# Second copies of rates, keys and excited keys for the next head pair, and a new order of the pair's stages in an RWKV mixer

## What was changed

Rates, keys and excited keys get a second copy, taken in turn by even and odd pairs (`KDS`, `AS`, `lanes` with a pair index), and so does the output sum (`YS`). With that the next pair's stages can be evicted before this pair's turns are read, and the table of woven stages is rewritten: the square, sums and root of the keys, the first lora products, the decays and most exponentials stand in the front, seven VectorE stages stand in the level loop, and the last scalings, the turn of the second direction's excited keys (tok 4) and the output of the pair before stand behind the loop. The waits for PSUM banks are derived from the table (`bank_holders`, `banks_free`) instead of written by hand, the sums of the keys go to PSUM bank 6 instead of 4, and the semaphore of the preparation is split in several.

```diff
-    at = {("M", 0): [("tok", 0), ("step", 1)], ("N", 0): [("tok", 1), ("step", 2)],
-          ("I", 0): [("step", 3)], ("M", 1): [("tok", 2), ("step", 4)],
-          ("N", 1): [("tok", 3), ("step", 5)], ("I", 1): [("square", 0), ("tok", 4), ("bonus", 0), ("step", 6)],
-          ("M", 2): [("sums", 0), ("step", 7)], ("N", 2): [("small", 0), ("root", 0), ("step", 8)],
-          ("I", 2): [("lora", 0), ("step", 9)], ("K", 0): [("lora", 1), ("step", 10)],
-          ("K", 1): [("spread", 0)], ("K", 2): [("lora", 2), ("ystate", 0), ("lora", 3), ("ysum", 0), ("decay", 0)],
-          ("Z", 0): [("power", 0)], ("Z", 1): [("power", 1)], ("Z", 2): [("decay", 1)],
-          ("Z", 3): [("power", 2), ("keys", 0)], ("Z", 4): [("power", 3), ("keys", 1)], ("Z", 5): [("ksum", 0)],
-          ("Z", 6): [("alpha", 0)], ("Z", 7): [("tilde", 0), ("alpha", 1)], ("Z", 8): [("tilde", 2)], ("Z", 9): [("tilde", 4)],
-          ("Z", 10): [("tilde", 3)], ("Z", 11): [("tilde", 1)], ("Z", 12): [("tilde", 6)], ("Z", 13): [("tilde", 5)],
-          ("F", 0): [("ymean", 0)], ("F", 1): [("ycentre", 0)], ("F", 2): [("tilde", 7)], ("E", 1): [("yvar", 0)],
-          ("E", 2): [("gsmall", 0)], ("P", 0): [("groot", 0)], ("P", 1): [("yspread", 0)],
-          ("B", 1): [("yout", 0)], ("P", 2): [("yout", 1)], ("B", 2): [("yout", 2)]}
+    at = {("M", 0): [("square", 0), ("step", 1), ("lora", 0)], ("N", 0): [("sums", 0), ("step", 2), ("small", 0)],
+          ("I", 0): [("root", 0)], ("M", 1): [("step", 3), ("tok", 0)], ("N", 1): [("step", 4)],
+          ("I", 1): [("lora", 1), ("step", 5), ("decay", 0), ("step", 6)], ("M", 2): [("tok", 1), ("step", 7)],
+          ("N", 2): [("tok", 2), ("power", 0), ("step", 8)], ("I", 2): [("tok", 3), ("decay", 1)],
+          ("K", 0): [("power", 1), ("lora", 2), ("step", 9), ("bonus", 0)],
+          ("K", 1): [("step", 10), ("spread", 0), ("ystate", 0), ("ysum", 0), ("tilde", 1)],
+          ("K", 2): [("power", 2), ("lora", 3), ("keys", 0)], ("Z", 1): [("keys", 1)], ("Z", 2): [("power", 3)],
+          ("Z", 4): [("ksum", 0)], ("Z", 6): [("tilde", 4)], ("Z", 8): [("alpha", 0)], ("Z", 10): [("tilde", 3)],
+          ("Z", 12): [("tilde", 0)], ("Z", 14): [("alpha", 1)], ("F", 0): [("tok", 4)], ("F", 1): [("ymean", 0)],
+          ("F", 2): [("ycentre", 0)], ("E", 1): [("tilde", 2)], ("E", 2): [("yvar", 0), ("gsmall", 0)],
+          ("P", 0): [("tilde", 6)], ("B", 0): [("tilde", 7)], ("P", 1): [("tilde", 5)], ("B", 1): [("groot", 0)],
+          ("P", 2): [("yspread", 0)], ("B", 2): [("yout", 0)], ("Y", 0): [("yout", 1), ("yout", 2)]}
...
-        KD, A = sb("wkv_kd", [P, 2, T0]), sb("wkv_a", [P, 2, T0])
-        PAIRED = sb("wkv_exc_rho", [P, 2 * (T0 + 2 * SEQ) + 2 * T0 - SEQ - CTX - CHUNK])
-        lanes = PAIRED[:, 0:2 * (T0 + 2 * SEQ)].rearrange("p (d t) -> p d t", d=2)
-        EXC, RHO = lanes[:, :, SEQ:SEQ + T0], (lanes[:, :, 0:SEQ], lanes[:, :, SEQ + T0:])
+        KDS, AS = sb("wkv_kd", [P, 2, 2, T0]), sb("wkv_a", [P, 2, 2, T0])
+        PAIRED = sb("wkv_rho_exc", [P, 4 * (SEQ + T0) + 3 * CHUNK])
+        lanes = PAIRED[:, 0:4 * (SEQ + T0)].rearrange("p (k d t) -> p k d t", k=2, d=2)
...
-        RP, Y0 = sb("wkv_rho_state", [P, 2, SEQ]), sb("wkv_y", [P, SEQ])
+        RP, YS = sb("wkv_rho_state", [P, 2, SEQ]), sb("wkv_y", [P, 2, SEQ])
...
-        SQ, CSQ = KK, RP[:, 0, :]
+        SQ, CSQ = KK, ROOTS[:, :]
...
                     if name == "tok":
+                        banks_free(k, name, n)
+                        EXC, A, KD = pair(k)
...
-                        if q:
-                            pe.wait_ge(*(prep_kept(q, 1), lora_kept(q, 2), prep_kept(q, 2), lora_kept(q, 6))[n])
+                        banks_free(k, name, n)
...
-                        pe.wait_ge(*(turn_kept(k, 6) if q else lora_kept(q, LORAS)))
+                        banks_free(k, name, n)
                         for t in range(tiles):
-                            last = nc.tensor.matmul(ps[:, 4, 2 * t:2 * t + 2], SQ[:, t * P:(t + 1) * P], core.head_sum[:, 0:P:HEAD],
+                            last = nc.tensor.matmul(ps[:, 6, 2 * t:2 * t + 2], SQ[:, t * P:(t + 1) * P], core.head_sum[:, 0:P:HEAD],
                                                     start=True, stop=True)
...
-                        if k >= 1:
-                            dve.wait_ge(pair_done.sem, pair_done.base + k)
-                        last = nc.vector.tensor_copy(Y0[:, :].rearrange("p (t o c) -> p o t c", o=2, c=CHUNK),
+                        if k >= 2:
+                            dve.wait_ge(pair_done.sem, pair_done.base + k - 1)
+                        last = nc.vector.tensor_copy(YS[:, k % 2, :].rearrange("p (t o c) -> p o t c", o=2, c=CHUNK),
                                                      half_pair(name, i).rearrange("p o (t c) -> p o t c", c=CHUNK))
...
-                        if n == (7 if q else FIRST_TILDES[-1]):
+                        if n == (LAST_TILDE if q else FIRST_TILDES[-1]):
                             ins.then_inc(tilded.sem, 1)
```

More of the change, by code:

```diff
@@ L2194, in by_vector, with turn_stage @@
         return ring_v.sem, ring_v.base + n_v * k + kept_v[name, i]
-    TURN, BONUS, PREPS = 6, 11, 12
     TURNS = ("V", "A0"), ("A1", "KD0"), ("KD1",), ("EXC0",), ("EXC1",)
     TURNED = sum(TURNS, ())
[L2199 to L2204, removed]
+    order = [stage for name, i, _ in jobs for stage in weave.get((name, i), ())]
+    PREP_ORDER = [stage for stage in order if stage[0] in ("sums", "lora", "spread")]
+    FIRST_ORDER = [stage for stage in first if stage[0] in ("sums", "lora", "spread")]
+    TURN_ORDER = [stage for stage in order if stage[0] in ("tok", "bonus")]
+    LAST_TILDE = [n for what, n in order if what == "tilde"][-1]
     def prep_stage(q, name, n):
-        return prep_job(q, (PREP_ORDER if q else FIRST_ORDER).index((name, n)))
+        return prep_done.sem, prep_done.base + len(PREP_ORDER) * q + (PREP_ORDER if q else FIRST_ORDER).index((name, n)) + 1
+    def turn_stage(k, name, n):
+        return turn_done.sem, turn_done.base + len(TURN_ORDER) * k + TURN_ORDER.index((name, n)) + 1
     def level_kept(signals, k, i):
@@ L2213, in lora_kept, with turn_kept, bonus_kept, banks_of @@
     def lora_kept(q, n):
-        return prep_s.sem, prep_s.base + PREP_S * q + n
-    def turn_kept(k, n):
-        return prep_s.sem, prep_s.base + PREP_S * k + LORAS + n + 1
+        return lora_s.sem, lora_s.base + 8 * q + n
+    def turn_kept(k, what):
+        return turn_s.sem, turn_s.base + len(TURNED) * k + TURNED.index(what) + 1
     def prep_kept(q, n):
-        return prep_v.sem, prep_v.base + PREP_V * q + n
+        return prep_v.sem, prep_v.base + 2 * q + n
+    def bonus_kept(k):
+        return bonus_v.sem, bonus_v.base + k + 1
     def lora_bank(q, n):
         return 2 * n if q == 0 else 4
+    def banks_of(k, name, n):
+        if name == "lora":
+            return lora_bank(k + 1, n), lora_bank(k + 1, n) + 1
+        if name == "tok":
+            return (4, 5, 6) if len(TURNS[n]) == 2 else (4, 5)
+        return {"bonus": (6,), "sums": (6,), "spread": (4, 5), "ymean": (4,), "yvar": (5,), "yspread": (4,)}.get(name, ())
     def phases():
@@ L2232, in active, with released @@
         return 0 <= k < DT if stage in TURN_STAGES else k >= 1
+    def bank_holders():
+        held, before, at_loop = {}, {}, {}
+        for k in phases():
+            for name, i, _ in jobs:
+                if 0 <= k < DT and (name, i) == ("T", 0):
+                    at_loop[k] = held.get(6)
+                if 0 <= k < DT and (name, i) == ("F", GROUPS - 1):
+                    held[6] = k, name, i
+                for what, n in woven_at(k, name, i):
+                    if active(k, what):
[3 more added lines that the diff above has]
+        return before, at_loop
+    holders, loop_holder = bank_holders()
+    def released(k, name, n):
+        if name == "F":
+            return by_vector(k, name, n)
+        if name == "lora":
+            return lora_kept(k + 1, 2 * n + 2)
+        if name == "tok":
+            return turn_kept(k, TURNS[n][-1])
+        if name == "bonus":
+            return bonus_kept(k)
+        if name == "sums":
+            return prep_kept(k + 1, 1)
+        if name == "spread":
+            return prep_kept(k + 1, 2)
+        if name == "ymean":
+            return centred.sem, centred.base + k
+        if name == "yvar":
+            return ginverted.sem, ginverted.base + k
+        return tail_step.sem, tail_step.base + 3 * (k - 1) + 2
     with ExitStack() as scope:
@@ L2411, in _, with pair @@
             def _(pe):
+                def pair(k):
+                    return lanes[:, k % 2, :, SEQ:], AS[:, k % 2, :, :], KDS[:, k % 2, :, :]
+                def banks_free(k, name, n):
+                    for job in holders[k, name, n]:
+                        pe.wait_ge(*released(*job))
                 def ring_free(k, name, i):
@@ L2470, in solve @@
                                         if i:
```

(40 more changed lines are left out.)

69 lines of the change are left out of this document (29 added, 40 removed).

## The computation

```python
def wkv_scan(s0, decay, k, v, kk, a, r, reverse):
    ...
    def step(S, inp):
        w_t, k_t, v_t, kk_t, kka_t = inp[:5]
        S = (S * w_t[:, :, None, :]
             - jnp.einsum('bhij,bhj->bhi', S, kk_t)[..., None] * kka_t[:, :, None, :]
             + v_t[..., None] * k_t[:, :, None, :])
        y = jnp.einsum('bhij,bhj->bhi', S, inp[5]) if emit else None
        return S, y
    ...

def rwkv_readout(y, r, k_sum, v, g, r_k, ln_g, ln_b, wo, dtype):
    mean = jnp.mean(y, axis=-1, keepdims=True)
    var = jnp.mean(jnp.square(y - mean), axis=-1, keepdims=True)
    yn = ((y - mean) * lax.rsqrt(var + GN_EPS)).reshape(B, L, D_MODEL) * ln_g + ln_b
    bonus = (jnp.sum(r * k_sum * r_k.astype(jnp.float32), axis=-1, keepdims=True) * v).reshape(B, L, D_MODEL)
    return ((yn + bonus) * g).astype(dtype) @ wo
```

## Where the time went without the edit

| | before |
|---|---|
| time, median of 3 runs | 3052.41 us (3048.86 to 3057.22) |
| time of the profiled execution | 3061.24 us |
| span of the profiled execution | 3059.5 us |
| TensorE matmul busy | 2708.0 us, 89% |
| VectorE busy | 1845.0 us, 60% |
| ScalarE busy | 1140.6 us, 37% |
| granted TensorE clock, mean | 0.948 |

### Profiler output for the unedited kernel

How to read it: one execution, slowest core, us unless ns; L and a number is a source line. 1 busy time by engine, 2 the same in 40 slices (tenths; PEclk the granted TensorE clock), 3 DMA queues, 4 the chain that set the end, 5 groups by cost and what they waited for, 6 DMA issues and landing times. The chain is left out here.

```text
span 3059.5 us, 67330 instructions
## 1 busy us (share of the span) xinstructions
PE 2708.0 (89%) x29772; PEld 2373.9 (78%) x29772; DVE 1845.0 (60%) x2886; ACT 1140.6 (37%) x1770; POOL 31.7 (1%) x46
## 2 busy tenths in 40 slices
PE   4988989999997999677777787899989999889998
PEld 4977979999996788466666676788877775678887
DVE  7666775655546743677777765756566544466642
ACT  4326443222224433544444434433335325354421
POOL 0011000000000000000000000000000000000000
PEclk9999989999996999799999998899989898999999
DMA  7320223344322323100000003455521110122332
GB/s 260 113 93 28 91 86 124 121 132 137 128 73 69 102 95 120 53 21 25 25 25 25 25 17 114 144 193 184 176 91 50 62 42 1 56 83 97 97 95 85
DMA packets 89937, 272.18 MB, mean 89 GB/s; under 512 B 9440, under 2 KB 14688, under 8 KB 89568
## 3 DMA queue, kind: packets, MB, share of 16 engines
q1 hardware_dynamic: 85088, 258.17, 25.5%
q10 hardware_dynamic: 4608, 10.49, 1.0%
HBM read 252.11 MB, written 16.52 MB: 88 GB/s over the span
## 5 line engine op out<-in xcount | busy, mean ns | idle before, releaser
L427 DVE TENSOR_TENSOR weights_low<-raw_weights,weights_high 128x1024 fp32r<-128x1024 f32 (+3 forms) x333 | 356.4, 1072 | 704.3 <-ACT weights_high L396 703.6
L396 ACT ACTIVATE weights_high<-raw_weights 128x1024 fp32r<-128x1024 f32 (+3 forms) x333 | 310.9, 935 | 974.1 <-PE psum L223 932.9
L223 PE MATMUL psum<-mlp_in_high,weights_high 128*128 128x512 f32 (+1 forms) x1120 | 371.4, 368 | 21.5 <-DVE mlp_in_low L964 16.4
L223 PE MATMUL psum<-mlp_in_low,weights_high 128*128 128x512 f32 (+1 forms) x1120 | 369.7, 367 | 0.0
L223 PE MATMUL psum<-mlp_in_high,weights_low 128*128 128x512 f32 (+1 forms) x1120 | 369.6, 367 | 0.0
L223 PEld LDWEIGHTS psum<-mlp_in_high,weights_high 128*128 128x128 f32 x1120 | 208.6, 190 | 49.2 <-issue 17.5
L223 PE MATMUL psum<-hidden_high,weights_low 128*128 128x384 f32 (+1 forms) x768 | 229.5, 352 | 0.0
L223 PE MATMUL psum<-hidden_high,weights_high 128*128 128x384 f32 (+1 forms) x768 | 229.5, 352 | 0.0
L223 PE MATMUL psum<-hidden_low,weights_high 128*128 128x384 f32 (+1 forms) x768 | 229.5, 352 | 0.0
L223 PEld LDWEIGHTS psum<-mlp_in_high,weights_low 128*128 128x128 f32 x1120 | 208.7, 190 | 24.4
L223 PEld LDWEIGHTS psum<-mlp_in_low,weights_high 128*128 128x128 f32 x1120 | 209.0, 190 | 23.9
(11 more groups left out here) (470 smaller groups left out, 5209.6 us busy)
## 6 DMA issues: line engine op xcount, KB each, us to landing
raw_weights<-in_mlp_w SPq DMA_DIRECT2D x96, 512.0 KB, 4.3
mod_space<-in_ada SPq DMA_DIRECT2D x56, 512.0 KB, 3.6
pool_u<-in_ada SPq DMA_DIRECT2D x56, 512.0 KB, 3.8
raw_weights<-in_w_up SPq DMA_DIRECT2D x44, 512.0 KB, 3.3
work<-in_ada SPq DMA_DIRECT2D x32, 512.0 KB, 5.1
raw_weights<-in_mlp_w SPq DMA_DIRECT2D x64, 256.0 KB, 2.9
raw_weights<-in_w_down SPq DMA_DIRECT2D x16, 512.0 KB, 3.5
raw_weights<-in_w_in SPq DMA_DIRECT2D x12, 512.0 KB, 4.8
```

The source lines that it names most:

```text
L223: last = nc.tensor.matmul(out[:, a, :] if wide else out, w[:, cols], x[:, at, t0:t1], start=first, stop=final)
L396: nc.scalar.activation(halves_of(ph, j)[0], raw_of(ph, j), ACT.Copy).then_inc(high.sem, 1)
L427: nc.vector.tensor_tensor(lo, raw_of(ph, j), hi.bitcast(F32), ALU.subtract).then_inc(split.sem, 1)
```

## Measured

New time over old: 0.9772, so faster.

| | before | after |
|---|---|---|
| time, median of 4 runs | 3054.81 us (3048.86 to 3059.23) | 2985.78 us (2977.93 to 2989.29) |
| ratio, 95% interval | | 0.9772 (0.9744 to 0.9799) |
| span of the profiled execution | 3059.5 us | 2976.1 us |
| mean granted TensorE clock | 0.948 | 0.954 |

A forecast was written before the change was run, and what follows sets the result against it. The prediction took VectorE to pace TensorE inside the level loop. 6.2 less 1.5 plus 0.5, about 5 us per pair over seven pairs, gave some 35 of 3052 us: 3018 us predicted, range 3000 to 3046.

The forecast's parts named there:

- 6.2 us less per pair: Level loop: with seven VectorE stages left in it, 19.3 us per loop expected, 6.2 less than 25.5.
- some 14 us: Level loop: VectorE work expected to stay of 23.4 us after stages of 9.5 us are taken out, below 18.7.
- its price from the last pair's loop of before: Level loop: the last pair's 18.7 us, with no next pair, taken as the loop's price with VectorE out of the way.
- half a microsecond of gain a pair: Front: one turn and the lora products' wait leave, ScalarE gets exponentials and two more switches; half a microsecond gained.
- The step that failed: Front: lora products no longer wait right behind the key sums, 10.2 us over six pairs, set against added ScalarE work.
- The first side: Front, gain: one turn fewer, and no lora wait right behind the key sums (10.2 us over six pairs).
- The other side: Front, cost: ScalarE gets the exponentials and two more function switches; no separate size given.
- 1.5 us more a pair: Behind the loop: three more scalings and one turn, where VectorE is already busy 14.5 of 18.5 us; 1.5 us more.
- The strongest case against a gain: Front: lora products wait for queued ScalarE evictions, keys load late; 7 us per pair, about 3066 us; chance of slower 0.10.
- The freed copy of the summed output: Output sum: its second copy frees the last copy from the tail before it; no size given.

## Looking back

### Why the time fell by twice the forecast

The kernel fell from 3054.8 to 2985.8 us, 69 us; some 35 were forecast. The cause of the gain is the order of the stages in the engines' queues, not the second copies: with the copies, the derived waits and the new bank of the key sums, but the old order, the kernel took 3063.4 us, 0.2% more than before. The order's gain has two parts. With the new order, but the loop's stages put back where they were, the kernel took 3033.8 us; taking them out of the loop gave the last 48.0 us, to 2985.8.

**The loop was forecast rightly.** The forecast was 6.2 us less per pair, since VectorE paced the loop. Measured: the seven loops that have a successor fall from 176.2 to 129.6 us, 6.65 a pair; with the stages put back in the loop they took 175.6 us again. One loop's VectorE work fell from 23.2 to 16.2 us, and TensorE's waits for mask products from 37.7 to 5.8 us over the pairs read. The forecast had left VectorE some 14 us; with 16.2 it stands level with TensorE's 15.9. Of the 46.6 us that the seven loops lost, 31.2 are idle time of TensorE and 15.4 its busy time, at granted clocks of 1.00 in six loops, where before five had 0.87 or 0.93. That clock did not make the loops of before long: the one shown here, at 0.87, took as long as others at 0.93 and at 1.00, 25.3 us (columns: stretch, length, busy time of TensorE's products and weight loads, VectorE, ScalarE and GpSimd, granted clock, DMA share, GB/s):

```profile
1428.04:1453.35 25.31, 19.55 (x965) 18.02 (x957) 23.17 (x32) 13.05 (x24) 0.00 (x0) 0.87 0.00 1
```

The forecast took its price from the last pair's loop of before, 18.7 us, which already ran without woven stages; loops after take 18.1 to 19.7.

**The front was mis-sized: half a microsecond of gain a pair was forecast, 3.7 measured** (six fronts, 181.5 to 159.3 us). The step that failed is the one that set the lora products' waits, of which it counted one kind (10.2 us over six pairs, behind the key sums), against exponentials and two more function switches on ScalarE, and let them nearly cancel. The first side was too small. Before, three of the four lora products, the spread of the key norms and a later turn stood behind an eviction of their bank that had not ended. TensorE's waits of before show the other kinds:

```profile
PE psum L2622 <- ACT wkv_decay L2754: 10.8, 6, 1.8
...
PE psum L2604 <- ACT wkv_a_ga L2745: 4.5, 6, 0.8
...
PE psum L2638 <- ACT wkv_decay L2754: 3.4, 6, 0.6
PE psum L2622 <- DVE wkv_kk L2917: 2.9, 6, 0.5
```

Here L2622 is the lora product, L2604 a turn and L2638 the spread. With the 10.2 these are 31.8 us, 5.3 a pair. Nor is one of them a gain by itself: with the new bank for the key sums and the old order the 10.2 us were gone, but a state step behind waited 1.5 us a pair instead, and TensorE's idle time in the six fronts fell by 4.6 us only. In the new order other products stand between, and of these kinds the waits of after keep 0.6 us a pair at one lora product.

TensorE's idle time in the six fronts fell from 35.1 to 15.7 us, while its busy time fell by 2.8 only. The state steps give back part of it: they wait for VectorE, which has 5.4 us more work in a front, for 9.6 us in the six fronts, where hardly a wait of theirs shows before.

That the spacing counts was tested by taking it away: with two lora products put next to each other at the place of the later one, the kernel took 34.9 us more. In the profiled executions the fronts grew by 34.3 us, of which 12.8 are idle time and 21.5 the same products at a lower clock. The turn that left the front counts too: put back there, with a lora product and the spread moved to make room, it cost 13.7 us, and the fronts took 174.5 us, so that 15.1 of the 22.2 us gained were gone. Spacing and the turn's removal share the room in the front and can't be told apart further by these runs.

The other side was too large. The switches did come: ScalarE loads its function table three times in a front instead of once. ScalarE in order of time, changed kernel:

```profile
1444.41 1.28 ACT L2802 ACT_TABLE_LOAD   x1 [0.42 <-PE psum L2667]
1445.70 1.05 ACT L2802 ACTIVATE wkv_decay<-psum,wkv_parameters 128x384 f32<-128x384 f32 x2
1446.78 1.28 ACT L2810 ACT_TABLE_LOAD   x1
1448.07 0.85 ACT L2810 ACTIVATE wkv_kk<-wkv_small 128x768 f32<-128x768 f32 x1
```

A load takes 1.28 us, and the next function starts right behind it. ScalarE is busy 16.75 of 25.65 us in that front, and no product waits for these loads, as its evictions have room. The Trainium skill, "ScalarE: Activation LUTs", section "What ACT_TABLE_LOAD costs", puts the load at about 1283 ns, which the trace confirms, and a switch at about 2.66 us with a drain; no such drain shows here: 1.29 us lie between the starts of load and function, and the second load starts 0.03 us behind the end of the function ahead of it. Whether a switch costs depends on where it falls: in the kernel with the second lora product moved up right behind the first, which took 3040.7 us, one fell between two turns, and the next lora product waited 2.0 us.

**The products behind the loop were forecast with the wrong sign: 1.5 us more a pair, against 0.9 us less measured** (130.8 to 124.2 us over the seven). The forecast added VectorE's new scalings as if they stood on the path, since VectorE was busy 14.5 of 18.5 us. But its work there waits for products, and it had gaps before the next one came. VectorE in order of time, behind the loop, before:

```profile
1610.59 0.69 DVE L2853 TENSOR_TENSOR wkv_t<-psum,wkv_eye 128x512 f32<-128x512 f32 x1 [1.05 <-PE psum L2535]
...
1615.57 0.76 DVE L2867 TENSOR_TENSOR wkv_b<-psum,wkv_chunk_decay 128x256 f32<-128x256 f32 x2 [1.72 <-PE psum L2553]
```

and after, the same stretch of the same pair:

```profile
1557.41 0.69 DVE L2901 TENSOR_TENSOR wkv_t<-psum,wkv_eye 128x512 f32<-128x512 f32 x1
1558.01 0.95 DVE L2981 TENSOR_TENSOR wkv_kd<-wkv_kd,wkv_decay 128x768 f32<-128x768 f32 x1
1558.88 0.75 DVE L2915 TENSOR_TENSOR wkv_b<-psum,wkv_chunk_decay 128x256 f32<-128x256 f32 x2
1559.55 0.95 DVE L2984 SCALAR_TENSOR_TENSOR wkv_a<-wkv_a,wkv_decay 128x768 f32<-128x768 f32 x1
1560.41 0.68 DVE L2901 TENSOR_TENSOR wkv_t<-psum,wkv_eye 128x512 f32<-128x512 f32 x1
```

The scalings run back to back with the evictions, in time that was idle. So they cost nothing, which is what the forecast missed. The gain of 0.9 us is another matter. TensorE's idle time behind the seven loops fell from 28.3 to 20.7 us, though the turn's products were added. But 6.2 of these 7.6 us are waits for nothing that the profile shows ("issue"), 8.3 us before and 2.1 after; the largest kind of each kernel in TensorE's waits over the pairs read, before and after:

```profile
PE psum L2532 <- issue: 4.3, 3, 2.1
...
PE psum L2614 <- issue: 1.7, 2, 1.2
```

With the loop's stages put back, and so no further scalings there, such waits made 17.3 us and the stretches took 133.4 us. Their cause stays open, and with it most of this gain; which of the moved output stages took which wait away wasn't tried alone.

**The strongest case against a gain did not come about.** The forecast had feared 7 us a pair in the front, from evictions queued behind ScalarE's other work and from keys loaded too late. The square of the keys does wait for a load of the next pair, but that wait ends at 1443.05 us in the front that begins at 1442.72, and no product stands still for it there. The freed copy of the summed output, which the forecast named without a price, was worth little too: the front's first product still waits 0.9 us for that copy, 1.1 before.

So of the 75.5 us that the pairs' stretch lost in the profiled executions the forecast had the loop's 47 nearly right (43). It had 3.5 of the front's 22, and behind the loop 10.5 the other way where 7 were gained. The medians, which hold the scatter of the rest of the kernel, make 69.

### What to carry to other kernels

Where each engine takes its stages in the order of the program, sum all waits of the kind "product behind the eviction of its own bank", not only one row. Taking one of them away can let another wait come up in its place, as with the new bank alone; here a new order, with other products between and one turn fewer, took them away together. A busy share says what an engine can still take only with the gaps' cause beside it: where VectorE's gaps end on TensorE's products, it can take work for nothing, and where TensorE's gaps end on VectorE, each microsecond taken out is gained, until the two stand level. A second copy of a buffer may be worth nothing by itself, and be what an order needs: here the next pair's keys and rates are evicted while this pair's are still read.

### What the runs showed of the hardware

Behind a wait of 2.5 us more time was lost than the wait itself. In the kernel with two lora products together at the top of the front, TensorE was busy 1.57 of 4.06 us, and then the granted clock was 0.63 over 13.8 us, a mixture of its two levels, 1.2 and 2.4 GHz. In the two kernels with such a wait the six fronts were 34.3 and 51.6 us longer in the profiled execution, and 21.5 and 26.8 us of this were the same products at a lower clock. The kernel before has waits of 1.7 and 1.8 us in its fronts at a clock of 1.00. The Trainium skill, "TensorE: Matmul & The Clock Gate", section "What's actually happening", names these two levels and says that recent activity decides between them; the row agrees in that the fall follows the wait. But in the kernel with both lora products at the later place the clock was also 0.66 in the first 9 us of one front, ahead of that wait, and the kernel with the copies alone had 0.89 to 0.95 in its fronts, where the longest wait is 2.0 us. What sets it off there stays open, so the waits are not shown to be the whole cause of the lower clock.

The load of a function table on ScalarE took 1.28 us, and 1.29 to 1.30 us lay between its start and that of a function that did not have to wait.
